# Gate weights by column halves, residual rows loaded later, and the embedding's products from split parts, in a decoder layer's tail

**Profiler page.** How to read it: one execution, slowest core, us unless ns; L and a number is a source line. 1 busy time by engine, 2 the same in 40 slices (tenths; PEclk the granted TensorE clock), 3 DMA queues, 4 the chain that set the end, 5 groups by cost and what they waited for, 6 DMA issues and landing times. The chain is left out here.

```text
span 937.1 us, 12264 instructions
## 1 busy us (share of the span) xinstructions
PE 896.6 (96%) x4816; PEld 658.4 (70%) x4816; DVE 503.9 (54%) x1043; ACT 343.3 (37%) x571; POOL 195.6 (21%) x169
## 2 busy tenths in 40 slices
PE   5999999999999999999999999998999999879896
PEld 4778778878877887888888888874555555434586
DVE  6368679759767999943333336474112112111766
ACT  5534453535355357622222243111122122112465
POOL 0052253327134433000000000001333332221000
PEclk9999999999999999999999999998999999999899
DMA  7430321121131111551222219969999999999701
GB/s 278 168 103 23 114 80 54 58 101 57 35 113 45 46 56 46 213 177 73 85 94 101 101 37 395 355 228 349 421 419 422 420 417 421 418 422 393 270 23 68
DMA packets 28801, 180.35 MB, mean 192 GB/s; under 512 B 5808, under 2 KB 6320, under 8 KB 17992
## 3 DMA queue, kind: packets, MB, share of 16 engines
q1 hardware_dynamic: 23624, 171.16, 46.3%
q0 software_dynamic: 5120, 8.41, 2.4%
HBM read 175.33 MB, written 12.59 MB: 201 GB/s over the span
## 5 line engine op out<-in xcount | busy, mean ns | idle before, releaser
L1097 PE MATMUL bank<-mT_parts,low_parts 128*128 128x512 f32 (+1 forms) x456 | 178.5, 394 | 0.0
L1097 PE MATMUL bank<-arena,cst 128*64 128x256 f32 (+2 forms) x918 | 135.9, 437 | 8.8 <-DMA arena<-in_w_expert 7.2
L1097 PE MATMUL bank<-mT_parts,x_parts 128*128 128x512 f32 (+1 forms) x328 | 132.7, 405 | 2.7 <-DVE arena L1766 2.3
L1097 PE MATMUL bank<-hT_parts,x_parts 128*128 128x512 f32 (+1 forms) x328 | 129.1, 394 | 0.0
L1701 DVE TENSOR_TENSOR low_parts<-arena,x_parts 128x1024 fp32r<-128x1024 f32 (+1 forms) x44 | 64.6, 1470 | 93.8 <-ACT x_parts L707 93.4
L2183 DVE TENSOR_TENSOR cst<-bank,chn 128x512 f32<-128x512 f32 x32 | 22.1, 692 | 168.1 <-PE bank L1505 168.1
L1097 PEld LDWEIGHTS bank<-arena,cst 128*64 128x64 f32 (+1 forms) x918 | 64.4, 141 | 64.6 <-issue 31.6
L1097 PEld LDWEIGHTS bank<-mT_parts,low_parts 128*128 128x128 f32 (+1 forms) x456 | 85.0, 186 | 21.2
L1753 DVE SCALAR_TENSOR_TENSOR arena<-arena,chn 128x512 f32<-128x512 f32 x116 | 99.1, 912 | 0.0
L2334 POOL DMA_INDIRECT mT<-x_rows,table x32 | 33.0, 1031 | 270.5 <-DVE table L2113 257.6
L1097 PE MATMUL bank<-arena 128*128 128x64 f32 (+9 forms) x400 | 79.8, 332 | 0.0
(11 more groups left out here) (303 smaller groups left out, 1582.0 us busy)
## 6 DMA issues: line engine op xcount, KB each, us to landing
arena<-in_w_expert SPq DMA_DIRECT2D x21, 2048.0 KB, 26.8
arena<-in_w_expert SPq DMA_DIRECT2D x26, 1024.0 KB, 23.9
arena<-in_w_cm SPq DMA_DIRECT2D x32, 512.0 KB, 3.5
arena<-in_w_gate SPq DMA_DIRECT2D x7, 1536.0 KB, 6.5
yT<-in_w_expert SPq DMA_DIRECT2D x5, 2048.0 KB, 23.2
hT<-in_w_expert SPq DMA_DIRECT2D x4, 2048.0 KB, 25.1
arena<-in_w_tm SPq DMA_DIRECT2D x4, 1536.0 KB, 6.9
arena<-in_w_branch SPq DMA_DIRECT2D x8, 768.0 KB, 7.8
```

The costliest lines, as they stand in the source:

```text
L1097: return pe.matmul(out, lhsT, rhs, start=start, stop=stop)
```

**Old kernel.**

- median of 3 runs: 933.99 us (933.07 to 936.02)
- the profiled execution: time: 939.01 us
- its span: 937.1 us
- mean granted TensorE clock: 0.988 of full speed
- TensorE (PE) busy: 896.6 us, 96%
- VectorE (DVE) busy: 503.9 us, 54%
- ScalarE (ACT) busy: 343.3 us, 37%
- HBM read / written: 175.33 MB / 12.59 MB

**Reference program.**

```python
x = x + hier_moe(h2, ...)                       # two expert rows are added per token
hp = rmsnorm(x, g_ple[i])
x = x + jax.nn.sigmoid(hp @ w_ple_gate[i]) * (p[i] @ w_ple_proj[i])
return rmsnorm(x, g_final)
```

**Patch.** The gate's weights are laid out by column halves instead of input blocks: buffer 0 holds output columns 0 to 511 of all eight blocks, buffer 1 the rest, and rounding and remainder go in pieces of 512 columns. Gate products of the first row tile wait for each piece instead of the whole first buffer, and for each half of the turned rows. SyncE issues only residual row 0 ahead of the scatters' end; the second weight half and residual rows 1 to 3 are issued behind the first expert rows. The embedding's product is formed from high and low parts of p and of its weights: ScalarE rounds p and the first half of the weights behind expert 31's copy of the hidden block and ahead of the scaling of expert 31's rows, VectorE takes the remainders, and TensorE does three products of parts instead of one in float32, in the order column half 0 for all row tiles, then half 1. Several tail buffers change place.

```diff
-        pg_w = [Place(0).take(4096), Place(24).take(4096)]
-        pg_low = [parts_in("pg_low0", "arena", [P, 4096])[:, :], parts_in("pg_low1", "arena", [P, 4096], 24 * 256)[:, :]]
-        pg_high = [parts_in("pg_high0", "yT", [P, 4096])[:, :], parts_in("pg_high1", "arena", [P, 4096], 40 * 256)[:, :]]
+        pg_w = [Place(64).take(4096), Place(48).take(4096)]
+        pg_low = [parts_in("pg_low0", "arena", [P, 4096], 64 * 256)[:, :], parts_in("pg_low1", "arena", [P, 4096], 48 * 256)[:, :]]
+        pg_high = [parts_in("pg_high0", "arena", [P, 4096], 16 * 256)[:, :], parts_in("pg_high1", "arena", [P, 4096], 88 * 256)[:, :]]
...
             sp.dma_start(pple_w, w_pp).then_inc(pw_loaded, 16)
             sp.dma_start(p_in, pT).then_inc(pw_loaded, 16)
             sp.dma_start(pg_w[0], w_pg[0, :, :]).then_inc(pg_loaded[0], 16)
-            sp.wait_ge(down_done, 29)
-            sp.dma_start(pg_w[1], w_pg[1, :, :]).then_inc(pg_loaded[1], 16)
-            for t in range(2):
-                x2_row_back(t)
+            sp.wait_ge(down_done, 25)
+            x2_row_back(0)
             sp.wait_ge(routed, 1)
...
             for t in range(T):
-                if t >= 2:
+                if t:
                     x2_row_back(t)
                 if t == 0:
                     for cols, loaded in ((slice(0, 512), rows_loaded[0]), (slice(512, D), gmix_then_rows_loaded)):
                         for k in range(2):
                             sp.dma_start(yk[0][:, k, cols], expert_rows[k * SEQ:k * SEQ + P, cols]).then_inc(loaded, 16)
+                    sp.wait_ge(up_done, 31)
+                    sp.dma_start(pg_w[1], w_pg[1, :, :]).then_inc(pg_loaded[1], 16)
                     continue
...
-            def round_pg(k):
-
-                b, part = k // 4, slice(k % 4 * D, (k % 4 + 1) * D)
-                if k % 4 == 0:
-                    act.wait_ge(pg_loaded[b], 16)
-                act.activation(pg_high[b][:, part], pg_w[b][:, part], ACT.Copy,
-                               scale=chn[:, G_PLE + k:G_PLE + k + 1]).then_inc(rounded, 1)
+            def round_pg(half):
+
+                act.wait_ge(pg_loaded[half], 16)
+                for k in range(KD):
+                    part = slice(k * 512, (k + 1) * 512)
+                    act.activation(pg_high[half][:, part], pg_w[half][:, part], ACT.Copy,
+                                   scale=chn[:, G_PLE + k:G_PLE + k + 1]).then_inc(rounded, 1)
+
+            def round_ple(half):
+
+                cols = slice(half * 512, (half + 1) * 512)
+                act.activation(pple_high[:, :, cols], pple_w[:, :, cols], ACT.Copy).then_inc(branch_then_ple_rounded, 1)
 
             for n in range(NEXP + 1):
                 if n:
                     hidden_copy(n - 1, (n - 1) % 2)
+                if n == NEXP:
+                    act.wait_ge(pw_loaded, 32)
+                    act.activation(p_high[:, :, :], p_in, ACT.Copy).then_inc(branch_then_ple_rounded, 1)
+                    round_ple(0)
                 if n < NEXP:
                     gate_sigmoid(n, n % 2)
                 if n:
...
-            act.wait_ge(up_done, 27)
-            act.wait_ge(down_done, 30)
-            def ple_out(t):
-
-                act.wait_ge(ple_mm, 2 * t + 1)
-                act.activation(ple_rows[t][:, 0:512], PA[:, :], ACT.Copy).then_inc(ple_copied[0], 1)
-
-            for t in range(T):
-                ple_out(t)
-                round_pg(2 * t)
-                round_pg(2 * t + 1)
+            def ple_out(n):
+
+                act.wait_ge(ple_mm, n + 1)
+                act.activation(ple_rows[n % T][:, n // T * 512:(n // T + 1) * 512], PA[:, :], ACT.Copy).then_inc(ple_copied[0], 1)
+
+            round_ple(1)
+            for n in (0, 2):
+                ple_out(n)
+            round_pg(0)
+            for n in (4, 6):
+                ple_out(n)
...
             for t in range(T):
                 if t < 2:
                     h3_rounding(t)
+                if t == 0:
+                    round_pg(1)
                 act.wait_ge(x3_ready, t + 2)
...
-            def ple(t):
-                for half in range(2):
-                    if t:
-                        pe.wait_ge(ple_copied[half], t)
-                    for k in range(2):
-                        last = mm((PA, PB)[half][:, :], p_in[:, k, t * P:(t + 1) * P],
-                                  pple_w[:, k, half * 512:(half + 1) * 512], k == 0, k == 1)
-                    last.then_inc(ple_mm, 1)
-
-            pe.wait_ge(pw_loaded, 32)
-            for t in range(T):
-                ple(t)
+            def ple(n):
+
+                half, t = divmod(n, T)
+                tokens, cols = slice(t * P, (t + 1) * P), slice(half * 512, (half + 1) * 512)
+                if n >= 2:
+                    pe.wait_ge(ple_copied[n % 2], n // 2)
+                if t == 0:
+                    pe.wait_ge(branch_then_ple_split, 3 * KD + 2 + half)
+                for k in range(2):
+                    last = split_product((PA, PB)[n % 2][:, :], p_high[:, k, tokens], p_low[:, k, tokens],
+                                         pple_high[:, k, cols], pple_low[:, k, cols], k == 0, k == 1)
+                last.then_inc(ple_mm, 1)
+
+            for n in range(2 * T):
+                ple(n)
...
             for t in range(T):
-                pe.wait_ge(h_rounded, KD + 2 * (t + 1))
-                if t == 0:
-                    pe.wait_ge(rounded, PG_ROUNDED + KD)
                 for half in range(2):
...
                     for k in range(KD):
+                        if half == 0 and k % 4 == 0:
+                            pe.wait_ge(h_rounded, KD + 2 * t + k // 4 + 1)
+                        if t == 0:
+                            pe.wait_ge(rounded, PG_ROUNDED + half * KD + k + 1)
                         mm(bank[:, :], h_high[:, k, tokens], weights(pg_high, k), k == 0, False)
+                    for k in range(KD):
+                        if half == 0 and k % 4 == 0:
+                            pe.wait_ge(h3_split, 2 * t + k // 4 + 1)
+                        mm(bank[:, :], h_low[:, k, tokens], weights(pg_high, k), False, False)
                     if n == 1:
                         turn_rows(1, x3_ready, 3, x3_turned, h3_split)
-                    if half == 0:
-                        pe.wait_ge(h3_split, 2 * (t + 1))
                     for k in range(KD):
-                        mm(bank[:, :], h_low[:, k, tokens], weights(pg_high, k), False, False)
-                    for k in range(KD):
-                        if n == 0:
-                            pe.wait_ge(gate_split, PG_SPLIT + k + 1)
+                        if t == 0:
+                            pe.wait_ge(gate_split, PG_SPLIT + half * KD + k + 1)
                         last = mm(bank[:, :], h_high[:, k, tokens], weights(pg_low, k), False, k == KD - 1)
...
-            for t in range(3):
-                ple_second_half(t)
-                pg_remainder(2 * t)
-                pg_remainder(2 * t + 1)
+            def ple_low(half):
+
+                cols = slice(half * 512, (half + 1) * 512)
+                dve.wait_ge(branch_then_ple_rounded, 3 * KD + 2 + half)
+                dve.tensor_tensor(pple_low[:, :, cols], pple_w[:, :, cols], pple_high[:, :, cols].bitcast(F32),
+                                  ALU.subtract).then_inc(branch_then_ple_split, 1)
...
+            dve.wait_ge(branch_then_ple_rounded, 3 * KD + 1)
+            dve.tensor_tensor(p_low, p_in, p_high[:, :, :].bitcast(F32), ALU.subtract).then_inc(branch_then_ple_split, 1)
+            ple_low(0)
+            ple_low(1)
+            ple_out(1)
+            ple_out(3)
+            pg_remainders(0, 0, 3)
+            ple_out(5)
+            pg_remainders(0, 3, KD)
+            ple_out(7)
...
                 if t == 0:
-                    ple_second_half(3)
                     h3_remainder(0)
-                    for k in range(6, KD):
-                        pg_remainder(k)
+                    pg_remainders(1)
                 if t == 1:
                     h3_remainder(1)
```

More of the change, by code:

```diff
@@ L237, in build @@
         yflat = yT[:, :, :, :].rearrange("p b r s -> p (b r s)")
-        ple_rows = [Place(at, memory).take(D) for at, memory in ((16, yflat), (20, yflat), (16, arena), (20, arena))]
+        ple_rows = [yflat[:, t * D:(t + 1) * D] for t in range(T)]
         x_flat = x_sb[:, :, :].rearrange("p t d -> p (t d)")
@@ L276, in build @@
         p_in = hT_flat[:, 2 * D:2 * D + 2 * SEQ].rearrange("p (k s) -> p k s", k=2)
-        junk1, junk3 = bias_flat[:, 0:D], Place(72).take(D)
+        hT_parts_flat = hT_parts[:, :, :].rearrange("p k s -> p (k s)")
+        pple_low = hT_parts_flat[:, 0:2 * D].rearrange("p (k d) -> p k d", k=2)
+        p_low = hT_parts_flat[:, 2 * D:2 * D + 2 * SEQ].rearrange("p (k s) -> p k s", k=2)
+        pple_high = parts_in("pple_high", "arena", [P, 2, D])
+        p_high = parts_in("p_high", "arena", [P, 2, SEQ], 8 * 256)
```

(61 more changed lines are left out.)

**Outcome.** The edit cost 0.6% of the run time.

The changed kernel took 939.66 us (median of 10 runs, 938.22 to 941.18); the kernel before, in the same comparison, 934.89 us (10 runs, 932.60 to 936.73). The ratio is 1.006, 95% interval 1.0047 to 1.0073: slower by 0.6%, 4.8 us.

What follows compares the result with a forecast made beforehand. Bound by a chain, not an engine: last expert's product, scatter, row 0's load, additions, transposes, rounding, gate products. +2.6 and +0.5, less 1.5, 0.7 and 1.1, gave -0.2 us; predicted 933.6 us, range 929.5 to 937.5.

Steps and rivals of the forecast that it cites:

- The delay on VectorE's queue: VectorE before row 0's additions: three subtractions and gate half 0's low parts free it near 877.5; 1 to 3 us delay, +0.5 summed.
- case against: Embedding: TensorE idles to about 863.6, then half clock; VectorE's queue ends 3 us later still: 937.5 us; slower had chance 0.27.
- The gain of the later loads: Behind the scatter: 2 MB gate weights and 0.5 MB residual rows stop competing; 1 to 2 us less waiting, 1.5 summed.
- The delay of 2.6 us by rounding ahead of the last expert's scaling: ScalarE rounds p and half the weights, 1.1 us each, so scaling the last expert's rows starts near 862.3, 2.6 late.
- Fewer passes of TensorE: Embedding's product on TensorE: 32 passes, 14.3 us, become 48 of about 0.25, 12 us.
- Half a row for the gate's start: Start of the gate products: they begin on half a rounded row, gaining 0.7 us.
- half the slow stretch at its start: Gate's first products: a smaller gap may keep the clock up, saving up to 2.3 us; half counted, 1.1.
- That TensorE, dense to its last product, carries the start of the gate to the end: From the gate's start at 879.94: TensorE is dense to its last product, so the end moves with that start and TensorE's pace.
- That the second weight half would land in time: Gate weights' second half, loaded behind row 0, should land before TensorE wants it near 888.

**Why the prediction was wrong.**

The main cause: the embedding's product from high and low parts reaches its last copy later than the float32 product did, and VectorE's additions of row 0, on which the gate's products hang, now stand in its queue behind that copy; in the kernel before the copy stood behind them. With the split product alone taken back (float32 product, all else as changed) the kernel took 935.58 us, 1.0008 of the kernel before (0.9992 to 1.0024), against 939.66 us and 1.006 (1.0047 to 1.0073) with it. Moving only the additions, ahead of that copy and of the last five remainders, gave 937.04 us, 1.0031.

- **The delay on VectorE's queue, 0.5 us in the sum: the term that failed.** The forecast followed the queue to its end at 17.8 us behind the last expert's product and compared that with row 0's second half, which in the kernel before had waited for its load. Row 0's first addition stood at 15.1 there, so that the forecast's own queue was 2.7 us late, of which the sum took 0.5. The trace has this addition at 20.75, 5.6 us late. Most of the other 3 us is TensorE's clock. TensorE stands idle for 3.84 us while ScalarE and VectorE split the operands, and then works at a granted clock of 0.50, the 1.2 GHz level: about 14 products start 0.43 us apart instead of 0.23, some 2.7 us. The forecast took 0.25 for all 48 products and kept the slow clock for its case against, priced there at 3 us. With four products of constants in the idle time the clock stayed at 1.00 and the additions came 2.7 us earlier; the timed gain was only 0.9 us, with overlapping intervals. In two other traces with the same embedding (row 0's additions moved ahead; the later loads issued early again) the slow stretch was about eight products, some 1.6 us. So the clock's part is shown for the profiled execution and open for the median. The Trainium skill, in "TensorE: Matmul & The Clock Gate", section "Back-to-back issue gap", gives N/1.2 ns between isolated products at the low clock and N/2.4 + 2.5 at the high one, 427 and 216 ns for 512 columns; the trace has 430 and about 230. The 131 ns that the same section of the Trainium skill gives for a stream of weight loads and products is not reached in this trace.
- **The gain of the later loads, 1.5 us, taken off the sum: it was worth nothing.** The loads did make room: the scatters landed 7.4 us behind the last expert instead of 9.8, and with the second weight half and residual row 1 issued early again 11.7. (The wait for the last scatter fell further, from 7.36 to 2.79 us, but it also began later; with the float32 product put back it was 4.92, and the landing again at 7.4.) But the loads and VectorE's queue are two paths that meet at the additions, and the later one counts, not their sum. Already in the kernel before VectorE had waited only 0.43 us for row 0's load. In the changed kernel the addition starts straight behind a copy, with no DMA wait. With the additions moved ahead they found their rows loaded 6 us earlier, counted from the last expert. With the second weight half and residual row 1 issued early again the kernel took 940.06 us, 1.0061: the same.
- **The delay of 2.6 us by rounding ahead of the last expert's scaling: on the same unused path.** p landed 0.3 us behind the last expert (forecast 0.4), and the scaling did start 2.2 us behind the last expert's product. It cost nothing, as the scatter still landed with time to spare. Here the sum was charged 2.6 us for nothing; the two mistakes partly hid each other.
- **Fewer passes of TensorE.** The forecast saw 14.3 us of float32 work turn into 12. A float32 product takes about 0.88 us (twelve took 10.57 with the float32 product put back), a product of parts 0.23 at full clock, and three replace one. The Trainium skill ("FP8 and Floating Point Precision", section "TensorE Precision Notes") counts four passes for true FP32, which these traces bear out: 0.88 is near four times 0.23. At most about 3 us could be saved, 14.3 less 48 x 0.23; the 3.84 us of preparation, where 0.4 had been idle before, is more than that before the clock is counted.
- **Half a row for the gate's start, 0.7 us, and half the slow stretch at its start, 1.1 us: the gains came.** From row 0's addition to the gate's first product it takes 3.6 us instead of 5.1, and the first sixteen gate products take 4.98 us instead of 6.03. But the turn of row 1 now comes eight products later in TensorE's order, and VectorE's additions of row 1, behind eight remainders instead of two, end only 1.2 us ahead of it. The forecast gave neither a price. So from the gate's first product to that turn it takes 10.6 us instead of 9.8. Behind the turn hang VectorE's additions of rows 2 and 3 and the roots of all four rows; the first sigmoid comes 46.3 us behind the last expert instead of 41.4, and from there the tail is as long as it was (35.5 us, 35.9 before). How much of this the place of the turn costs, and how much row 1's later additions, was not run by itself.
- **That TensorE, dense to its last product, carries the start of the gate to the end: not quite.** What reached the end was the turn of row 1 and the chain of additions, roots and sigmoids behind it. With the float32 product put back the gate started 0.5 us earlier than in the kernel before (19.7 against 20.2 us behind the last expert), yet the first sigmoid came at the same 41.4.
- **That the second weight half would land in time: right.** TensorE ran into it without a wait, and issuing it earlier changed nothing.

The forecast's sum gave -0.2 us (933.8 us from its own median of 933.99, where it wrote 933.6). In the profiled executions row 0's first addition comes 5.6 us later, the gate's first product follows it 1.5 us sooner, the turn of row 1 follows that 0.8 us later, and the rest is 0.5 us shorter: 4.4 us together, of the 4.8 that were timed.

**What to carry to other kernels.**

Where two paths meet, take the later one, not the sum: a shorter load is worth nothing while the consumer stands in an in-order queue behind other work, so read what the instruction in front of the consumer waits for. Splitting a small product's operands saves TensorE passes only if the preparation is hidden; with TensorE idle meanwhile, the cost here was the wait and then a stretch of products at the low clock. When a chain of small steps on other engines sets the end, follow the step that heads this chain: with the float32 product back the gate started 0.5 us earlier than before, and the end did not move, as the turn of row 1 came when it had come before. And a wait that got shorter need not be a gain: look whether it ends earlier or only begins later.

**What the runs showed of the hardware.**

Behind an idle time of 3.84 us TensorE lost some 2.7 us more: about 14 products at 0.43 us instead of 0.23. Behind idle times of 3.87 and 3.88 us, in the runs with row 0's additions moved ahead and with the loads issued early again, the first products still started 0.23 to 0.34 us apart, and about eight slow ones followed. Four float32 products of constants in that gap kept the granted clock at 1.00. And the wait for the last scatter depends on what else is queued for DMA: 2.79 us with 2.5 MB less queued, 7.00 with it, in kernels that differ in nothing else.
